# A layer of attention and RG-LRU on eight cores: small matmuls grouped by shape, some loads asked for later, w_out laid out by load

## The chip, the cores and the metric

The kernel runs on the eight cores of one Trainium2 chip. Each core works on its own prompt stream and two of the sixteen running streams; the cores exchange nothing. The time is that of the slowest core, in device microseconds, as the median over several executions.

A core has TensorE for matmuls (PE in the profile, its weight loads PEld), VectorE (DVE), ScalarE (ACT), GpSimd (POOL) and SyncE (SP). Here POOL computes nothing; it asks for those loads that turn float32 into bfloat16 on the way. SP asks for the other transfers. Each engine works through its own instructions in the order written, and waits on semaphores.

## The reference

One layer: an input projection, attention in a band of chunks beside a linear recurrence, gates, an output projection, a residual and a layer norm.

```python
z = jnp.einsum('btd,de->bte', x, w_in) + b_in              # D_MODEL 2048 -> D_IN 4608
q, k, v, g_attn, x_lru, g_lru = jnp.split(z, SPLIT_POINTS, axis=-1)
# attention: 16 query heads, 4 key/value heads of 64; chunks of 64 frames see two chunks back
s = jnp.einsum('bnqhgd,bnkhd->bnhgqk', q, k) * (HEAD_DIM ** -0.5) - slopes * dist
m = jnp.maximum(jnp.max(s, axis=-1, keepdims=True), sink)
e = jnp.exp(s - m)
p = e / (jnp.sum(e, axis=-1, keepdims=True) + jnp.exp(sink - m))
o_attn = jnp.einsum('bnhgqk,bnkhd->bnqhgd', p, v)
# recurrence: conv of width 4, then gates r, i from 64x64 blocks
xc = conv_b + sum(conv_in[:, j:j + T] * conv_w[j] for j in range(CONV_WIDTH))
a = jnp.exp(-LRU_C * r * softplus(-lam))
h = scan(a, sqrt(1 - a * a) * (i * xc))
u = jnp.concatenate([o_attn * silu(g_attn), h * silu(g_lru)], axis=-1)
y = layer_norm(DEEPNORM_ALPHA * x + u @ w_out, ln_g, ln_b)
```

The prompt has 2048 frames per stream, the running streams 32 new frames each, with 128 cached keys and values.

## The kernel before

**Passes.** A core takes its 2048 frames in two passes of 1024; pass 1 also takes the 64 frames of the running streams. x stands transposed in `xT` (16 slices of 128 model columns, L1191). The input projection goes by blocks of 128 output columns: `x0` to `x7` (recurrence input), `g0` to `g7` (its gate), `K0`, `K1`, `q0` to `q7`, `a0` to `a7` (attention gate), and `V`. `BLOCKS` writes the order out. A block is 16 matmuls of 128x512 for each group of 512 frames (L517), with the weights in one of three slots of `wb`, or in `wx` for blocks 3 and 4 of pass 0. In pass 0 the first three blocks run together, slice by slice, as `xT` lands (L499).

**Order.** `steps_in` puts everything else between the half groups of the projection: the 14 steps of each recurrence block (`L`) and the steps `A` and `B` of the attention units. All engines go through the same list. A unit is one chunk of 64 frames and one half `j` of the heads. Step A(n) has the values of unit n-2 (L659) and the scores of unit n (L609). Step B(n) has `turn` of unit n-1, the transposes of the probabilities (L626 to L634), and `o_turn` of unit n-2 (L671). Between them VectorE adds the bias and takes the maximum (L1019, L1024), ScalarE exponentiates (L852), VectorE moves the transposed probabilities from PSUM to `PTs` (L1053) and normalizes (L1035 to L1041). VectorE also does the convolution (L951), the scan (L984) and the gates.

**Shapes in a unit.** A unit has 192 keys, so the probabilities of each of its four head pairs `w` are transposed in two parts, 128 keys wide (the profile's form 128\*128, L629 and L632) and 64 keys wide (form 128\*64, L630 and L634; L626 and L627 for the running streams). The values come in the same two parts, over 128 and over 64 rows, added up in PSUM. Units 0 and 1 of each half in pass 0 have no frames ahead of them, and only one part. The loop over `w` is outside and the parts are inside.

**Loads.** POOL's queue begins with `identb` (L1193), the first halves of the first three blocks' weights (L1195), `xT` 0 to 7, the second halves (L1199), `xT` 8 to 15, blocks 3 and 4 into `wx` (L1187), the recurrence's gate weights `wg` (L1211) and the v weights `wv` (L1212). From there each weight block waits until the block that had its slot is done (`ip_done`). SP's queue begins with nine small tables (`c_const`, L1247), the cached keys and values copied from DRAM to DRAM (L1249, L1250), the v bias `bv` and the attention's `bias` (L1259, L1262). TensorE waits for `identb`, for all nine tables and for `init_d`, the clearing of PSUM (L1082), ahead of its first matmul; VectorE waits for the tables ahead of that clearing.

**Output projection.** At the end of a pass each 128 frames take 16 matmuls of 128x512 for each of four column groups: eight against `woB` (the recurrence's rows of w_out), eight against `woA` (the attention's rows). `woA` lies over the recurrence's buffers, so its four loads (L1232), one for each column group, wait for the last recurrence block and the last gate; in pass 0 the first weights and `xT` of pass 1 follow on the same queue. The layer norm's buffers `yy`, `lng`, `lnb` lie over `wg`, `bias`, `wv` and QT, so in pass 1 these wait until the last y is stored.

## Time and profile before

| what | us |
|---|---|
| median of 3 executions | 1190.5 |
| lowest, highest | 1185.71, 1191.11 |
| the profiled execution, its own time | 1188.01 |
| its span on the slowest core (core 7) | 1187.0 |
| spans of the eight cores | 1165.6 to 1187.0 |

The profile is of core 7. A line of the timeline has the start, the time from the first instruction's start to the last one's end, the engine, the source line, what is written from what, and how many; in brackets stands how long the engine was idle ahead of it and what released it. Durations of neighbouring matmuls overlap, so what one costs in a row is the distance between starts. A form such as 128\*64 gives the rows and columns of the weights in the array. "Software" is the DMA queue that POOL feeds, "hardware" the one that SP feeds; megabytes are those written, and a load that casts reads twice as many.

### The profile page before, as it was taken

To read this page: it belongs to the slowest core of one execution; us is meant where nothing else is said; L and a number is where in the kernel's file an instruction comes from. 1 tells how busy PE (TensorE), PEld (TensorE's weight loads), DVE (VectorE), ACT (ScalarE), POOL (GpSimd) and SP (SyncE) were. 2 spreads that over 40 slices of the span, in tenths; PEclk is the share of its full clock that TensorE was granted. 3 is DMA by queue.
4 is the path that set the end of the run, shared out by engine and by line. 5 is a ranking of instruction groups with operands and counts; after the bars stand their busy time and mean duration, and the time that the engine had idled before them with its cause. 6 is when DMAs were issued, how large, how long until landed. Compare 5 with 4: busy or idle time off the path is not lost.

```text
span 1187.0 us, 17330 instructions; the slowest of 8 cores (1165.6 to 1187.0 us)
## 1 busy us (share of the span) xinstructions
PE 1020.6 (86%) x5928; PEld 494.6 (42%) x5928; DVE 618.3 (52%) x1147; ACT 464.5 (39%) x810; POOL 69.2 (6%) x128
## 2 busy tenths in 40 slices
PE   2799989899988884999698989988888898879994
PEld 0246434444443431444344644444444443434442
DVE  2044565756667430655433537474656676615556
ACT  0154546465453600221335254636353544402111
POOL 4000000000000040000100000000000000000000
PEclk9899989999899997999999989999888889899998
DMA  9955445223222179965843122222221112296332
GB/s 144 158 101 89 73 76 84 41 49 54 36 37 36 25 124 186 241 182 173 188 82 57 26 43 37 36 37 36 37 36 31 32 29 36 36 179 247 144 124 89
DMA packets 33869, 103.06 MB, mean 87 GB/s; under 512 B 5292, under 2 KB 14508, under 8 KB 28280
## 3 DMA queue, kind: packets, MB, share of 16 engines
q0 software_dynamic: 25792, 60.33, 32.6%
q1 hardware_dynamic: 7992, 41.62, 10.1%
q8 instruction: 50, 0.82, 0.3%
q14 instruction: 35, 0.29, 0.1%
HBM read 144.53 MB, written 18.14 MB: 137 GB/s over the span
## 4 chain that ended last, share of the span: by engine, by line
PE 60%; DVE 11%; DMA 11%; issue 8%; ACT 7%; POOL 1%; DVEq 1%; ACTq 0%; POOLq 0%; SPq 0%
PE p_PS L517 31%; PE p_PS L679 16%; DMA s_woA<-wout 6%; PE p_PS L659 4%; DMA s_wx<-win 4%; PE p_PS L530 2%; DVE s_nmx L1024 1%; DVE s_ssc L1019 1%; DMA s_wb<-win 1%; PE p_PS L609 1%; ACT s_gbuf L795 1%; ACT s_P L852 1%; ACT s_tA L793 1%; DVE s_PTs L1053 1%; DVE s_ii L981 1%
## 5 line engine op out<-in xcount | busy, mean ns | idle before, releaser
L517 PE MATMUL p_PS<-s_xT,s_wb 128*128 128x512 bf16 (+1 forms) x2560 | 519.3, 359 | 21.8 <-ACT s_gbuf L795 8.1
L517 PEld LDWEIGHTS p_PS<-s_xT,s_wb 128*128 128x128 bf16 x2560 | 215.0, 103 | 265.9 <-issue 77.0
L679 PE MATMUL p_PS<-s_woA,s_uT 128*128 128x512 bf16 (+1 forms) x544 | 133.4, 393 | 21.7 <-DMA s_woA<-wout 21.7
L679 PE MATMUL p_PS<-s_woB,s_uT 128*128 128x512 bf16 (+1 forms) x544 | 126.2, 379 | 3.7 <-ACT p_PS L884 2.6
L852 ACT ACTIVATE s_P<-s_ssc,s_negm 128x193 bf16<-128x193 f32 (+3 forms) x272 | 99.9, 443 | 61.8 <-DVE s_negm L1026 56.9
L884 ACT ACTIVATE p_PS<-s_yy,s_lnst 128x2048 f32<-128x2048 f32 (+1 forms) x17 | 33.5, 1971 | 229.9 <-DVE s_lnst L1172 229.9
L1166 DVE SCALAR_TENSOR_TENSOR s_yy<-s_yy,p_PS 128x512 f32<-128x512 f32 (+1 forms) x68 | 45.3, 683 | 134.2 <-PE p_PS L679 126.7
L659 PE MATMUL p_PS<-s_V,s_PTs 128*128 128x65 bf16 (+1 forms) x496 | 70.8, 204 | 33.0 <-DVE s_PTs L1053 32.9
L679 PEld LDWEIGHTS p_PS<-s_woA,s_uT 128*128 128x128 bf16 (+1 forms) x544 | 54.8, 101 | 91.5 <-issue 32.6
L793 ACT ACTIVATE s_tA<-p_PS,s_bth 128x512 f32<-128x512 f32 (+1 forms) x80 | 48.8, 610 | 111.0 <-PE p_PS L517 110.9
L898 DVE SCALAR_TENSOR_TENSOR s_gbuf<-s_tA,s_gbuf 128x512 f32<-128x512 f32 (+1 forms) x40 | 23.9, 599 | 116.1 <-ACT s_gbuf L795 116.1
L679 PEld LDWEIGHTS p_PS<-s_woB,s_uT 128*128 128x128 bf16 (+1 forms) x544 | 53.3, 99 | 68.2 <-issue 5.5
L783 ACT ACTIVATE s_xl<-p_PS,s_bt 128x512 f32<-128x512 f32 x32 | 21.7, 685 | 147.6 <-PE p_PS L517 100.9
L659 PEld LDWEIGHTS p_PS<-s_V,s_PTs 128*128 128x128 bf16 (+1 forms) x496 | 46.5, 95 | 74.7 <-issue 52.8
L1187 POOL DMA_DIRECT2D s_wb<-win x63 | 33.4, 531 | 751.0 <-PE p_PS L517 696.7
L1024 DVE TENSOR_REDUCE s_nmx<-s_ssc 128x4 f32<-128x768 f32 (+2 forms) x68 | 62.7, 922 | 7.0
L1019 DVE TENSOR_TENSOR s_ssc<-p_PS,s_bias 128x768 f32<-128x768 f32 (+2 forms) x68 | 62.4, 917 | 7.0 <-PE p_PS L609 6.9
L951 DVE SCALAR_TENSOR_TENSOR s_xc<-s_xl,s_cw,s_xc 128x1024 f32<-128x1024 f32 (+1 forms) x48 | 63.3, 1319 | 3.2 <-issue 0.3
L1053 DVE COPY s_PTs<-p_PS 128x1024 bf16<-128x1024 bf16 x68 | 46.7, 687 | 32.8 <-PE p_PS L630 16.0
L499 PE MATMUL p_PS<-s_xT,s_wb 128*128 128x512 bf16 x96 | 25.5, 432 | 30.0 <-DVE p_PS L1082 23.6
L780 ACT ACTIVATE s_QT<-p_PS,s_bt 128x512 bf16<-128x512 f32 (+1 forms) x40 | 24.1, 611 | 61.5 <-PE p_PS L517 61.2
L1035 DVE TENSOR_TENSOR s_den<-p_PS,s_P 128x4 f32<-128x4 f32 x68 | 10.7, 157 | 63.3 <-PE p_PS L659 63.1
(142 smaller groups left out, 1018.1 us busy)
## 6 DMA issues: line engine op xcount, KB each, us to landing
s_wb<-win POOLq DMA_DIRECT2D x63, 512.0 KB, 5.6
s_yy<-xp SPq DMA_DIRECT2D x16, 1024.0 KB, 9.9
yp<-s_yy SPq DMA_DIRECT2D x16, 1024.0 KB, 5.1
s_woA<-wout POOLq DMA_DIRECT2D x8, 1024.0 KB, 19.3
s_xT<-xt POOLq DMA_DIRECT2D x16, 272.0 KB, 76.4
s_xT<-xt POOLq DMA_DIRECT2D x16, 256.0 KB, 28.5
s_woB<-wout POOLq DMA_DIRECT2D x4, 1024.0 KB, 13.5
s_wv<-wv POOLq DMA_DIRECT2D x2, 1024.0 KB, 34.8
```

The lines of the kernel that those rows point to most:

```text
L517: ins = e.matmul(PS[:, b, 0:hi - lo], lhsT=w[:, k * 128:(k + 1) * 128], rhs=xT[:, k, lo:hi], start=(k == 0), stop=(k == 15))
L659: ins = e.matmul(PS[:, 7, w * 65:(w + 1) * 65], lhsT=PTs[r0:r1, u % 2, col + w * 128:col + (w + 1) * 128], rhs=vt[r0:r1, 2 * j + w // 2, : ...
L679: ins = e.matmul(PS[0:nr, b, :], lhsT=uT[:, k, t * 128:t * 128 + nr], rhs=rhs, start=(k == 8), stop=(k == 7))
L793: t_a.on(e.activation(out=tA[s % 2][:, 0:hi - lo], in_=src, func=AF.Tanh, bias=bih, scale=0.5))
L852: ins = e.activation(out=P[:, u % 2, w, ko_:ko_ + nk + 1], in_=ssc[:, u % 2, w, ko_:ko_ + nk + 1], func=AF.Exp, scale=0.125, bias=negm[:, ...
L884: ysq_a.on(e.activation(out=PS[0:nr, b:b + 4, :].rearrange("p a b -> p (a b)"), in_=yy[0:nr, yb, :], func=AF.Square, bias=lnst[0:nr, yb, 5 ...
L951: lr_d.on(e.scalar_tensor_tensor(out=xc[:, 0:w], in0=xl[:, i:i + w], scalar=cw[:, c, i:i + 1], in1=xc[:, 0:w], op0=ALU.mult, op1=ALU.add))
L1019: k = tt_d.on(e.tensor_tensor(out=here.rearrange("p (h a) k -> p h a k", h=2), in0=PS[:, 3:5, 0:384].rearrange("p h (a k) -> p h a k", a=2 ...
L1024: k = tt_d.on(e.tensor_reduce(out=nmx[:, u % 2, :], in_=here, axis=AX.X, op=ALU.max, negate=True))
L1053: pc_d.on(e.tensor_copy(out=PTs[:, u % 2, :], in_=PS[:, 5, :].bitcast(BF16)))
L1166: n = yev_d.on(e.scalar_tensor_tensor(out=part, in0=part, scalar=ALPHA, in1=PS[0:nr, (t % 2) * 4 + cg, :], op0=ALU.mult, op1=ALU.add, accu ...
L1187: w_in_s[PL.slot[(p, i)]].on(e.dma_start(out=wtile(p, i), in_=win[i]), 16)
```

## The change

1. `turn` and `values`: the loop over the parts is now outside and the one over the four head pairs inside. All four transposes (or value matmuls) of one shape stand in a row, then the four of the other. In `values` only the first matmul of the unit has `start` and only the last has `stop`.
2. TensorE waits for `init_d` alone ahead of its first matmul, and for `identb` ahead of the first `turn`. VectorE waits for the tables behind the clearing of PSUM and of V.
3. POOL asks for `identb` behind blocks 3 and 4. `wg` and `wv` in pass 0 wait until the first three blocks are done; block 5 goes between them. In pass 1 block 3 goes ahead of the wait for the stored y, and blocks 4 and 5 between `wg` and `wv`. SP asks for `bv`, `bias` and the copies of the cache behind the first three blocks too.
4. w_out is given as two arrays. A load of `woA` now reads 16 KB in one piece for each partition and writes 8 KB; before it read eight pieces of 2 KB and wrote eight of 1 KB. The loads of `woB` are what they were.

```diff
-            for w in range(4):
-                if i >= 16:
-                    e.transpose(pt[:, w * 128:(w + 1) * 128], P[:, u % 2, w, 0:128], identb[:])
-                    ins = e.transpose(pt[0:NS, 512 + w * 128:512 + (w + 1) * 128], P[:, u % 2, w, 128:128 + NS], identb[:])
...
+            for k0, r0, r1, col in parts:
+                for w in range(4):
+                    ins = e.transpose(pt[r0:r1, col + w * 128:col + (w + 1) * 128], P[:, u % 2, w, k0:k0 + r1 - r0],
+                                      identb[:])
...
-            for w in range(4):
-                for pi, (vt, r0, r1, col) in enumerate(parts):
+            for pi, (vt, r0, r1, col) in enumerate(parts):
+                for w in range(4):
                     ins = e.matmul(PS[:, 7, w * 65:(w + 1) * 65],
                                    lhsT=PTs[r0:r1, u % 2, col + w * 128:col + (w + 1) * 128],
-                                   rhs=vt[r0:r1, 2 * j + w // 2, :], start=(pi == 0), stop=(pi == len(parts) - 1))
+                                   rhs=vt[r0:r1, 2 * j + w // 2, :], start=(pi == 0 and w == 0),
+                                   stop=(pi == len(parts) - 1 and w == 3))
...
-        e.wait_ge(c_idb.sem, 16)
-        e.wait_ge(c_const.sem, 16 * 9)
         e.wait_ge(init_d.sem, 1)
...
-        e.wait_ge(c_const.sem, 16 * 9)
         init_d.on(e.memset(PS[:, 3:8, :].rearrange("p a b -> p (a b)"), 0.0))
...
         init_d.on(e.memset(epsb[:], LN_EPS))
+        e.wait_ge(c_const.sem, 16 * 9)
...
-        c_idb.on(e.dma_start(out=identb[:], in_=ident_d), 16)
...
         for p in range(2):
-            nxt = 3
+            wload(p, 3)
             if p == 0:
-                wload(0, 3)
                 wload(0, 4)
-                nxt = 5
+                c_idb.on(e.dma_start(out=identb[:], in_=ident_d), 16)
+                e.wait_ge(ip_done.sem, 2 * KOUT)
             else:
                 for s in y_out:
                     e.wait_ge(s.sem, 16 * 2)
             wg_in.on(e.dma_start(out=wg[:].rearrange("p a c e -> p (a c e)"), in_=wg_d), 16)
+            if p == 1:
+                wload(1, 4)
+            wload(p, 5)
             wv_in.on(e.dma_start(out=wv[:].rearrange("p k n -> p (k n)"), in_=wv_d), 16)
...
-                woA_in[cg].on(e.dma_start(out=woA[:, cg, :, :], in_=wo3[:, 0:8, cg * 512:(cg + 1) * 512]), 16)
+                woA_in[cg].on(e.dma_start(out=woA[:, cg, :, :].rearrange("p k n -> p (k n)"), in_=wouta_d[cg]), 16)
...
             if p == 1:
                 for s in y_out:
                     e.wait_ge(s.sem, 16 * 2)
+            else:
+                e.wait_ge(ip_done.sem, 2 * KOUT)
             bv_in.on(e.dma_start(out=bv[:], in_=bv_d), 16)
```

TensorE, before, in pass 0: the end of one unit's `turn` (two of its four pairs), its `o_turn`, then values and scores of other units between half groups.

```order
L632 MATMUL p_PS<-s_identb,s_P 128x128
L634 MATMUL p_PS<-s_identb,s_P 64x128
L632 MATMUL p_PS<-s_identb,s_P 128x128
L634 MATMUL p_PS<-s_identb,s_P 64x128
L671 MATMUL p_PS<-s_identb,s_osb 128x128 x2
L517 MATMUL p_PS<-s_xT,s_wb 128x512 x8
L659 MATMUL p_PS<-s_V,s_PTs 128x65 x8
L609 MATMUL p_PS<-s_KT,s_QT 64x192 x8
```

The same place in the changed program, the whole `turn`.

```order
L636 MATMUL p_PS<-s_identb,s_P 128x128 x4
L636 MATMUL p_PS<-s_identb,s_P 64x128 x4
L675 MATMUL p_PS<-s_identb,s_osb 128x128 x2
L517 MATMUL p_PS<-s_xT,s_wb 128x512 x8
L662 MATMUL p_PS<-s_V,s_PTs 128x65 x8
L609 MATMUL p_PS<-s_KT,s_QT 64x192 x8
```

The eight transposes keep their place and stand in two groups. The eight value matmuls read alike in both lists, since their results have one size; inside them the order of the parts changed in the same way.

POOL's queue, before, from the first load to the weights that wait for a slot (`inproj_group` is the semaphore `ip_done`).

```order
L1193 DMA s_identb<-ident 128x128 [waits barrier_Pool_Activation_PE_DVE_SP_gather]
L1195 DMA s_wb<-win 128x1024 x3
L1191 DMA s_xT<-xt 128x1024 x8
L1199 DMA s_wb<-win 128x1024 x3
L1191 DMA s_xT<-xt 128x1024 x8
L1187 DMA s_wx<-win 128x2048 x2
L1211 DMA s_wg<-wg 128x2048
L1212 DMA s_wv<-wv 128x4096
L1187 DMA s_wb<-win 128x2048 [waits inproj_group] x7
```

The same stretch of the changed program.

```order
L1200 DMA s_wb<-win 128x1024 x3
L1193 DMA s_xT<-xt 128x1024 x8
L1189 DMA s_wx<-win 128x2048 x2
L1207 DMA s_identb<-ident 128x128
L1212 DMA s_wg<-wg 128x2048 [waits inproj_group]
L1189 DMA s_wb<-win 128x2048 [waits inproj_group]
L1216 DMA s_wv<-wv 128x4096
L1189 DMA s_wb<-win 128x2048 [waits inproj_group] x6
```

`identb` went from the first place to one behind `wx`, `wg` got a wait, and block 5 went ahead of `wv`.

POOL's queue between the passes, before: the loads of `xT` for pass 1 and what follows.

```order
L1191 DMA s_xT<-xt 128x1088 x15
L1211 DMA s_wg<-wg 128x2048 [waits y0_stored,y1_stored,y2_stored,y3_stored]
L1212 DMA s_wv<-wv 128x4096
L1216 DMA s_ckst<-ck 128x256 [waits v_ones_set]
L1217 DMA s_Vc<-cv 128x4x64
L1216 DMA s_ckst<-ck 128x256
L1217 DMA s_Vc<-cv 128x4x64
L1187 DMA s_wb<-win 128x2048 [waits inproj_group] x31
```

The same place in the changed program.

```order
L1193 DMA s_xT<-xt 128x1088 x15
L1189 DMA s_wb<-win 128x2048 [waits inproj_group]
L1212 DMA s_wg<-wg 128x2048 [waits y0_stored,y1_stored,y2_stored,y3_stored]
L1189 DMA s_wb<-win 128x2048 [waits inproj_group] x2
L1216 DMA s_wv<-wv 128x4096
L1220 DMA s_ckst<-ck 128x256 [waits v_ones_set]
L1221 DMA s_Vc<-cv 128x4x64
```

Block 3 went ahead of the wait for the stored y, blocks 4 and 5 ahead of `wv` and the cache.

## Rows read from the trace of the kernel before

**Rows 1.** Spans and granted clocks of the cores, the slowest.

```profile
core 7: 1187.0 us, clock 0.939
```

**Rows 2.** The page, part 1: busy us, share of the span, instructions.

```profile
PE 1020.6 (86%) x5928; PEld 494.6 (42%) x5928; DVE 618.3 (52%) x1147; ACT 464.5 (39%) x810; POOL 69.2 (6%) x128
```

**Rows 3.** Who waited for whom: us in total, times, longest us.

```profile
PE p_PS L659 <- DVE s_PTs L1053: 42.1, 22, 5.5
...
PE p_PS L499 <- DVE p_PS L1082: 23.6, 1, 23.6
...
PE p_PS L679 <- DMA s_woA<-wout: 21.7, 5, 11.6
```

**Rows 4.** Timeline of TensorE: start us, us, line, what, count [idle before].

```profile
129.77 0.41 PE L630 MATMUL p_PS<-s_identb,s_P 128*64 128x128 bf16 x4
130.11 3.63 PE L517 MATMUL p_PS<-s_xT,s_wb 128*128 128x512 bf16 x16
133.67 0.29 PE L659 MATMUL p_PS<-s_V,s_PTs 64*128 64x65 bf16 x4
133.90 0.36 PE L609 MATMUL p_PS<-s_KT,s_QT 64*64 64x192 bf16 x8
...
135.93 0.39 PE L632 MATMUL p_PS<-s_identb,s_P 128*128 128x128 bf16 x4
136.15 0.27 PE L671 MATMUL p_PS<-s_identb,s_osb 128*128 128x128 bf16 x2
...
144.35 0.22 PE L629 MATMUL p_PS<-s_identb,s_P 128*128 128x128 bf16 x1
...
145.68 0.28 PE L671 MATMUL p_PS<-s_identb,s_osb 128*128 128x128 bf16 x2
...
147.53 1.14 PE L659 MATMUL p_PS<-s_V,s_PTs 128*128 128x65 bf16 x8
148.60 0.36 PE L609 MATMUL p_PS<-s_KT,s_QT 64*64 64x192 bf16 x8
...
170.36 6.07 PE L517 MATMUL p_PS<-s_xT,s_wb 128*128 128x512 bf16 x16
```

**Rows 5.** Chain that ended last, by line: 120 to 425, then 665 to 1028 us.

```profile
by line: PE p_PS L517 44.1%; issue 10.0%; PE p_PS L659 7.2%; DVE s_ii L981 2.4%; PE p_PS L609 2.2%; DVE s_nmx L1024 2.0%; DVE s_ssc L1019 2.0%; ACT s_P L852 2.0%; PE p_PS L634 1.8%; ACT s_tA L793 1.8%; ACT s_gbuf L795 1.8%; PE p_PS L630 1.6
...
by line: PE p_PS L517 36.8%; issue 12.4%; PE p_PS L659 8.5%; DVE s_nmx L1024 3.2%; DVE s_ssc L1019 3.1%; DVE s_PTs L1053 2.3%; PE p_PS L609 2.3%; ACT s_P L852 2.3%; DVE s_xc L951 1.9%; ACT s_gbuf L795 1.8%; PE p_PS L634 1.7%; DVE s_ii L981 
```

**Rows 6.** Engines by stretch: length, PE, PEld, DVE, ACT, POOL busy, PEclk, DMA, GB/s.

```profile
120.00:425.00 305.00, 274.53 (x1619) 131.50 (x1617) 193.00 (x349) 160.44 (x287) 14.10 (x26) 0.96 0.32 53
665.00:1028.00 363.00, 318.35 (x2143) 158.29 (x2141) 218.57 (x443) 180.65 (x354) 12.51 (x23) 0.91 0.22 36
```

**Rows 7.** Timeline of TensorE in the first 60 us.

```profile
41.86 11.08 PE L499 MATMUL p_PS<-s_xT,s_wb 128*128 128x512 bf16 x42 [5.28 <-DMA s_xT<-xt]
54.04 1.46 PE L499 MATMUL p_PS<-s_xT,s_wb 128*128 128x512 bf16 x6 [1.10 <-DMA s_xT<-xt]
57.42 2.75 PE L517 MATMUL p_PS<-s_xT,s_wx 128*128 128x512 bf16 x12 [1.92 <-DMA s_wx<-win]
```

**Rows 8.** DMA queue (packets, MB, share of 16 engines) in 12:30, 30:42, 60:72 us.

```profile
q0 software_dynamic: 1103, 2.01, 78.5%
...
q0 software_dynamic: 909, 1.66, 103.3%
...
q0 software_dynamic: 443, 1.96, 95.6%
```

**Rows 9.** Timeline of TensorE after x0 to g0 of pass 1.

```profile
594.73 10.52 PE L517 MATMUL p_PS<-s_xT,s_wb 128*128 128x512 bf16 x54 [1.58 <-DMA s_wb<-win]
```

**Rows 10.** DMA queue in 410:424, 105.4:120, 440:452 us.

```profile
q0 software_dynamic: 1040, 1.05, 49.9%
...
q0 software_dynamic: 288, 1.57, 73.2%
...
q0 software_dynamic: 1804, 1.83, 113.0%
```

More of the change, by code:

```diff
@@ L284, in build @@
     sconv_d = din("sconv", [128, 48]); sh_d = din("sh", [128, 16])
-    win = din("win", [NBLK, 128, 2048]); wv_d = din("wv", [128, 4096]); wout_d = din("wout", [128, 32768])
+    win = din("win", [NBLK, 128, 2048]); wv_d = din("wv", [128, 4096]); wouta_d = din("wouta", [4, 128, 4096]); woutb_d = din("woutb", [128, 16384])
     bt_d = din("bt", [128, NBLK]); bv_d = din("bv", [128, 256])
@@ L617, in turn @@
             ko_, nk = keys_of(p, i)
+            if n == 0:
+                e.wait_ge(c_idb.sem, 16)
             if p == 1 and n == 0:
@@ L1217, in prog_pool @@
                     cv_in.on(e.dma_start(out=Vc[:, s, :, 0:64], in_=cv[s].rearrange("t (h d) -> t h d", h=4)), 16)
+            nxt = 6
             while nxt < NBLK:
@@ L1247, in prog_sp @@
             c_const.on(e.dma_start(out=dst, in_=src), 16)
-        for s in range(2):
-            win_out.on(e.dma_start(out=kws[s, 0:96, :], in_=ck[s, 32:128, :]), 16)
-            win_out.on(e.dma_start(out=vws[s, 0:96, :], in_=cv[s, 32:128, :]), 16)
         def rows(p, t, d_p, d_s):
@@ L1258, in prog_sp @@
                     e.wait_ge(s.sem, 16 * 2)
+            else:
+                e.wait_ge(ip_done.sem, 2 * KOUT)
             bv_in.on(e.dma_start(out=bv[:], in_=bv_d), 16)
@@ L1262, in prog_sp @@
             bias_in.on(e.dma_start(out=bias[:].rearrange("p u k -> p (u k)"), in_=bias_d), 16)
+            if p == 0:
+                for s in range(2):
+                    win_out.on(e.dma_start(out=kws[s, 0:96, :], in_=ck[s, 32:128, :]), 16)
+                    win_out.on(e.dma_start(out=vws[s, 0:96, :], in_=cv[s, 32:128, :]), 16)
             if p == 1:
@@ L1382 @@
     order = np.concatenate([_head_cols(0, b) for b in range(8)] + [np.arange(1024, 2048)])
-    wout = np.ascontiguousarray(Wo[order].reshape(16, 128, 2048).transpose(1, 0, 2)).reshape(128, 32768)
+    wo = Wo[order].reshape(16, 128, 2048).transpose(1, 0, 2)
+    wouta = np.ascontiguousarray(wo[:, 0:8].reshape(128, 8, 4, 512).transpose(2, 0, 1, 3)).reshape(4, 128, 4096)
+    woutb = np.ascontiguousarray(wo[:, 8:16]).reshape(128, 16384)
     bvt = np.ascontiguousarray(np.broadcast_to(bi[1280:1536], (128, 256)))
```

20 lines of the change are left out of this document (9 added, 11 removed).

## The prediction

> **What bounds the kernel now.** I read the cores' spans first, then the page's busy shares, then each wait of TensorE, then single instructions. The slowest core takes 1187.0 us of the profiled 1188.01 us, so about 1.0 us lies around the span [rows 1]. TensorE is busy for 86% of the span, VectorE for 52%, ScalarE for 39% [rows 2]: TensorE's instructions are the first place to look for time. Its largest waits are few [rows 3]: 42.1 us for the moved probabilities (22 times), 23.6 us ahead of its first matmul (for the clearing of PSUM), 21.7 us for woA. The change touches all three. I work against 1188.0 us; the median of the three runs is 2.5 us above that, and is added at the end.
>
> **Grouping the small matmuls.** No instruction is added or removed, only their order inside a unit changes, so the price of an order must come from units that have one shape. Such are the first two units of each head half in pass 0. Four transposes of 128*128 take from 135.93 to 136.15 us: 0.22 us. Four of 128*64 take from 129.77 to 130.11: 0.34 us. A unit with both shapes in turns takes from 144.35 to 145.68: 1.33 us [rows 4]. Eight at 0.055 us would be 0.44 us, so each of the eight changes of shape costs (1.33 - 0.44) / 8 = 0.11 us. Grouped it is 0.22 + 0.34 (which holds the change on the way out) + 0.11 (the change on the way in) = 0.67 us, a saving of 0.66 us. Values: four of 64 rows take from 133.67 to 133.90, 0.23 us, eight in turns from 147.53 to 148.60, 1.07 us [rows 4]; a change costs (1.07 - 0.46) / 8 = 0.08 us, grouped is 0.46 + 0.08 = 0.54 us, a saving of 0.53 us. Pass 0 has 32 units, four of them of one shape; pass 1 has 36, all with both: 64 units x 1.19 = 76 us of TensorE's time.
>
> Not all of it lies on the chain that sets the end. In 120 to 425 us values hold 7.2% of the chain, 22.0 us of the 28 x 1.07 + 4 x 0.23 = 30.9 us that they take: 71%. In 665 to 1028 us it is 8.5%, 30.9 of 38.5 us: 80%. Of the transposes L634 has 1.8% of 305 us, 5.5 of the 9.5 us that 14 units' four take at 0.17 us, then 1.7% of 363 us, 6.2 of 10.9 us: 57% in both [rows 5]. That gives 0.53 x (28 x 0.71 + 36 x 0.80) = 25.8 us and 0.66 x 64 x 0.57 = 24.1 us, 50 us together. This is right for a small step only; as TensorE gets shorter, other work becomes late. Late next is VectorE, which does the biased scores, maxima, moved probabilities and the scan in one fixed row: 193.0 of 305 us and 218.6 of 363 us, 63% and 60% [rows 6]. There is room on the whole, but its bursts already stop TensorE 22 times, and behind one of these stops 16 matmuls took 6.07 us against 3.63 us elsewhere [rows 4], at the lower granted clock, 1.2 GHz in place of 2.4. I give a fifth back: **-40 us**. The bounds are -25 (half of 50) and -76 (all of TensorE's saving).
>
> **The start.** TensorE no longer waits for the tables and ident. That by itself frees little: it starts at 23.6 us [rows 3], but waits again until 41.86 and until 54.04 for xT, and until 57.42 for the first block in wx [rows 7]. The loads set the end of this stage. What moves out of their way are bv, bias and the copies of the cache, on SP's queue. With these beside it, in 12 to 30 us, the software queue moved 2.01 MB, 0.112 MB/us; from 30 to 42 us, alone, 1.66 MB, 0.138 MB/us [rows 8]. So 18 x (0.138 - 0.112) = 0.47 MB was lost, 3.4 us at the higher rate. ident's issue ahead of all weights, some 0.7 us, moves behind them. Together **-4 us**; if the two queues don't hinder each other, only 0.7 us. On POOL's queue the gate weights, w5 and the v weights now wait for the first three blocks, near 51 us. They stood behind wx in the same queue anyway. But behind w4 must now land 0.5 MB of wg, 0.5 of w5, 1.0 of wv, 0.5 of w6 and about 1.3 MB of SP's: 3.8 MB, 22 us at the 0.171 MB/us of 60 to 72 us (1.96 MB in 95.6% of 12 us [rows 8]). TensorE does q0, q1 and x1 in this time, 96 matmuls of 0.22 us or 21 us: the cover is just as long, and up to 4 us of the gain can be lost there. Bounds -8 and 0 us. The moved wait for the tables on VectorE stands ahead of work that is first needed when the three blocks are done: at nothing, covered by over 25 us of loads.
>
> **Between the passes.** Before, w3 stood on POOL's queue behind the wait for the stored y and behind wg, wv and four cache loads, and TensorE waited 1.58 us for it [rows 9]. It now goes ahead of that wait, once x0's third group is done. **-1.6 us.** wg's own time of issue is still set by the stored y. wv falls behind g0's third group, with q0, q1, x1, q2, g1 and q3 between it and its use: at nothing, under some 40 us of matmuls. Bounds -2 and +2.
>
> **w_out's rows.** TensorE waits 21.7 us for woA, once for 11.6 us [rows 3]. A woA load alone, in pieces of 1 KB, has 1.05 MB in 49.9% of 14 us, 0.150 MB/us; a woB load, in the form that woA gets now, with a w load beside it, 1.57 MB in 73.2% of 14.6 us, 0.147 [rows 10]. So in quiet there is no gain. Crowded, small pieces run at 1.83 MB in 113% of 12 us, 0.135 MB/us [rows 10], and long ones at the 0.171 above. The three late loads have 3.15 MB: 23.3 against 18.4 us, 4.9 us in each pass, 9.8 us at most. The quiet rows say 0, the crowded ones 9.8; pass 0 is crowded, pass 1 less so, and I take **-4 us**, with bounds +2 and -10. The Trainium skill (DMA: Bandwidth & Descriptors, Specifications) gives 512 B as the least transfer at line rate; by it 1 KB pieces lose nothing, this term is zero and the time 4 us higher. By that rule the quiet rows agree and the crowded ones don't.
>
> The sum is 1188.0 - 40 - 4 - 1.6 - 4 = 1138.4; with 2.5 us up to the median 1140.9. I say **1140 us**.
>
> **Rivals.** (a) The other engines take over: each burst of VectorE absorbs what TensorE has saved since the last, half of the 50 us goes, and the time is 1140 + 15 = 1155. For it: the 22 waits for the moved probabilities [rows 3]. Against: VectorE is idle for more than a third of both stretches [rows 6]. The Trainium skill (TensorEngine Tiling (Array Packing), PSUM Bottleneck) says that emptying PSUM may become the bottleneck once TensorE is faster; this is that case. (b) All 76 us come through, because a shorter turn also feeds VectorE earlier, and VectorE's own waits shrink with it: 1140 - 36 = 1104. Against: the chain's shares of 57 to 80%. (c) The change doesn't do what it says: what costs 0.11 and 0.08 us is not the change of shape but something that grouping keeps, such as eight results in one bank. Then the loads alone gain: 1180 us. Against: the one-shape units, which write the same bank. (d) Slower: TensorE, with less to do, falls to the lower clock more often. Each such stall costs 6.07 - 3.63 = 2.4 us behind it, so it takes 21 more of them to eat the 50 us, and 25 more for 1140 + 60 = 1200. For it: the granted clock is 0.91 in the second stretch and 0.96 in the first [rows 6]. Against: there are 22 waits of that kind now, not all of them with a lower clock behind, and they would have to double.
>
> **How the numbers follow.** Forecast 0.62 (own range 1122 to 1150: the loads' bounds and 32 to 50 us of attention), (a) 0.18, (b) 0.07, (c) 0.07, (d) 0.06. About 0.5%, 6 us, is what a measurement of this kernel can tell from no change. The range holds the forecast and (a) with the loads' bounds, 1112 to 1166, and leaves out (b), (c) and (d), 0.20. Faster by over 0.5% are the forecast, (a), (b) and most of (c): 0.92; same 0.03; slower 0.05.
>
> **What would show it.** Transposes of two shapes in 0.6 to 0.7 us, values in 0.5 to 0.6 us. The two attention stretches about 40 us shorter together, VectorE's share of them near 66%. First matmul near 16 us, first one on wx near 53 us. No wait for w3 between the passes. Waits for woA of 15 to 20 us in all. The forecast is wrong if the waits for the moved probabilities grow from 42 us to over 65, if the steps keep their 1.33 and 1.07 us, or if the granted clock in attention falls under 0.88.

## The result: 1117.8 us, a gain in three parts

| | before | after |
|---|---|---|
| median, us | 1190.8 (4 executions) | 1117.82 (4 executions) |
| profiled execution, its own time | 1188.01 | 1118.29 |
| span of its slowest core | 1187.0 (core 7) | 1117.2 (core 2) |

The ratio of after to before is 0.9383, with a 95% interval of 0.933 to 0.9436: 73 us less (67 to 80). One execution of after, 1199.36 us, had four of its cores at a lower granted clock; the comparison leaves it out. The forecast of 1140 us had the sign right and its range holds the time, and it was 22 us too high.

The spans and clocks of after, four of the lines; they answer to [rows 1]:

```profile
core 0: 1111.5 us, clock 0.954
core 1: 1103.8 us, clock 0.945
core 2: 1117.2 us, clock 0.944
...
die 1 (median of its cores): 1109.1 us, clock 0.944
```

The granted clock is what it was (0.939 on the slowest core before). Part 1 of after's page, as [rows 2], and its DMA total:

```profile
PE 931.9 (83%) x5928; PEld 453.1 (41%) x5928; DVE 616.2 (55%) x1147; ACT 462.0 (41%) x810; POOL 66.5 (6%) x128
...
DMA packets 26701, 103.06 MB, mean 92 GB/s; under 512 B 5292, under 2 KB 6316, under 8 KB 20088
```

TensorE has the same 5928 instructions and is busy for 88.7 us less; VectorE and ScalarE are busy for what they were. So work has left TensorE alone, more of it than the kernel gained. Next, who waited for whom on TensorE in after, as [rows 3]:

```profile
PE p_PS L662 <- DVE s_PTs L1055: 51.4, 24, 5.6
PE p_PS L675 <- DVE s_osb L1043: 35.6, 19, 3.6
PE p_PS L499 <- DMA s_xT<-xt: 26.0, 3, 16.2
...
PE p_PS L517 <- ACT s_xl L785: 6.9, 1, 6.9
PE p_PS L683 <- DMA s_woA<-wouta: 6.2, 3, 3.6
```

The wait for woA fell from 21.7 to 6.2 us. That for the moved probabilities grew from 42.1 to 51.4 us, and a second one on VectorE grew more: `o_turn` waits for the normalized values `osb` for 35.6 us in 19 waits. Before, the same line of the view reads:

```profile
PE p_PS L671 <- DVE s_osb L1041: 13.6, 10, 3.9
```

The two together cost 55.7 us before and 87.0 us after. Part of what TensorE saved has turned into waiting for VectorE.

The steps themselves, in after's timeline of TensorE (columns as in [rows 4]):

```profile
140.57 0.73 PE L636 MATMUL p_PS<-s_identb,s_P 128*128 128x128 bf16 x8
141.23 0.29 PE L675 MATMUL p_PS<-s_identb,s_osb 128*128 128x128 bf16 x2
...
143.38 0.52 PE L662 MATMUL p_PS<-s_V,s_PTs 128*128 128x65 bf16 x8
143.83 0.36 PE L609 MATMUL p_PS<-s_KT,s_QT 64*64 64x192 bf16 x8
144.12 3.63 PE L517 MATMUL p_PS<-s_xT,s_wb 128*128 128x512 bf16 x16
```

From the first transpose to the start of `o_turn` it is 0.66 us (before 1.33), from the first value to the first score 0.45 us (before 1.07). Each unit saves 0.67 + 0.62 us, and 64 units save 83 us, close to the 88.7 us by which TensorE's busy time fell.

Where the time went, by stage. A stage begins with the first matmul of its kind; all are read from the timelines of the slowest core.

| stage | before | after | difference |
|---|---|---|---|
| start to the first matmul on wx | 57.4 | 52.3 | -5.1 |
| to the first one on the v weights | 47.3 | 48.7 | +1.4 |
| attention and recurrence of pass 0, to the first on woB | 321.6 | 299.5 | -22.1 |
| output projection, frames 0 to 255 | 49.3 | 35.5 | -13.8 |
| its rest | 82.9 | 82.9 | 0.0 |
| pass 1, to the v weights | 89.1 | 90.6 | +1.5 |
| attention and recurrence of pass 1 | 389.3 | 362.0 | -27.3 |
| output projection, frames 0 to 255 | 37.7 | 31.8 | -5.9 |
| its rest and the end | 112.4 | 114.0 | +1.6 |
| sum | 1187.0 | 1117.2 | -69.8 |

Attention gave 49 us, the first two tiles of the output projection 20 us, the start and the passage between the passes little. Such a table is one execution on one core: in six kernels with the same grouping and load order (after and five below) the attention stage of pass 0 took 299.5 to 305.8 us and that of pass 1 358.4 to 362.0 us. A stage is known to some 3 us.

The engines by stretch in after, where it does the same kind of work as in [rows 6]:

```profile
120.00:400.00 280.00, 231.51 (x1594) 111.49 (x1593) 192.32 (x348) 158.94 (x286) 13.79 (x26) 0.97 0.34 57
665.00:970.00 305.00, 245.22 (x1930) 122.67 (x1928) 203.62 (x418) 164.00 (x321) 11.16 (x21) 0.91 0.23 39
```

TensorE is down from 90% and 88% to 83% and 80%, VectorE up from 63% and 60% to 69% and 67%. The granted clock is 0.97 and 0.91, where it was 0.96 and 0.91 before.

### The profile page after: what moved, and what is told of

Read it like the earlier page. It is cut to its first block, busy times and chain, and to the rows that moved or that the text cites. A ratio compares the mean times of both kernels' runs of the same rounds, so it can differ in the third digit from the quotient of the medians.

```text
span 1117.2 us, 17332 instructions; the slowest of 8 cores (1103.8 to 1117.2 us)
## 1 busy us (share of the span) xinstructions
PE 931.9 (83%) x5928; PEld 453.1 (41%) x5928; DVE 616.2 (55%) x1147; ACT 462.0 (41%) x810; POOL 66.5 (6%) x128
## 4 chain that ended last, share of the span: by engine, by line
PE 46%; DMA 16%; DVE 15%; ACT 11%; issue 10%; DVEq 1%; POOL 1%; ACTq 0%; SPq 0%; POOLq 0%
PE p_PS L517 27%; PE p_PS L683 9%; DMA yp<-s_yy 6%; DMA s_woA<-wouta 4%; DMA s_xT<-xt 3%; PE p_PS L530 3%; ACT s_P L854 2%; DVE s_nmx L1026 2%; ACT s_tA L795 2%; DVE s_ssc L1021 2%; PE p_PS L662 2%; DMA s_lnb<-lnb 2%; ACT s_gbuf L797 1%; DVE s_xc L953 1%; DVE s_ii L983 1%
## 5 line engine op out<-in xcount | busy, mean ns | idle before, releaser
L517 PE MATMUL p_PS<-s_xT,s_wb 128*128 128x512 bf16 (+1 forms) x2560 | 514.6, 357 | 24.5 <-ACT s_gA L797 7.9
L517 PEld LDWEIGHTS p_PS<-s_xT,s_wb 128*128 128x128 bf16 x2560 | 212.8, 102 | 267.5 <-issue 76.6
L683 PE MATMUL p_PS<-s_woA,s_uT 128*128 128x512 bf16 (+1 forms) x544 | 128.6, 383 | 6.2 <-DMA s_woA<-wouta 6.2
L854 ACT ACTIVATE s_P<-s_ssc,s_negm 128x193 bf16<-128x193 f32 (+3 forms) x272 | 99.8, 443 | 70.0 <-DVE s_negm L1028 69.9
L785 ACT ACTIVATE s_xl<-p_PS,s_bt 128x512 f32<-128x512 f32 x32 | 21.7, 684 | 137.2 <-PE p_PS L517 89.1
L662 PE MATMUL p_PS<-s_V,s_PTs 128*128 128x65 bf16 (+1 forms) x496 | 32.8, 196 | 43.3 <-DVE s_PTs L1055 42.8
L662 PEld LDWEIGHTS p_PS<-s_V,s_PTs 128*128 128x128 bf16 (+1 forms) x496 | 25.3, 98 | 68.5 <-issue 57.9
L675 PE MATMUL p_PS<-s_identb,s_osb 128*128 128x128 bf16 x136 | 19.5, 226 | 35.7 <-DVE s_osb L1043 35.6
L636 PE MATMUL p_PS<-s_identb,s_P 128*128 128x128 bf16 (+1 forms) x528 | 48.7, 224 | 0.1
```

The source lines that it names most:

```text
L517: ins = e.matmul(PS[:, b, 0:hi - lo], lhsT=w[:, k * 128:(k + 1) * 128], rhs=xT[:, k, lo:hi], start=(k == 0), stop=(k == 15))
L636: ins = e.transpose(pt[r0:r1, col + w * 128:col + (w + 1) * 128], P[:, u % 2, w, k0:k0 + r1 - r0], identb[:])
L662: ins = e.matmul(PS[:, 7, w * 65:(w + 1) * 65], lhsT=PTs[r0:r1, u % 2, col + w * 128:col + (w + 1) * 128], rhs=vt[r0:r1, 2 * j + w // 2, : ...
L683: ins = e.matmul(PS[0:nr, b, :], lhsT=uT[:, k, t * 128:t * 128 + nr], rhs=rhs, start=(k == 8), stop=(k == 7))
L854: ins = e.activation(out=P[:, u % 2, w, ko_:ko_ + nk + 1], in_=ssc[:, u % 2, w, ko_:ko_ + nk + 1], func=AF.Exp, scale=0.125, bias=negm[:, ...
```

## Experiments: each part alone

The theory after the result: the gain is the sum of three parts that hardly touch each other, namely grouping (some 45 us), the load order (some 5) and w_out's rows (some 20). The rival: the parts need each other, for instance the shorter transfers of woA only count because TensorE arrives earlier. In what follows a gain in us is (1 - ratio) x 1190 us.

**Grouping alone.** `turn` and `values` of after in the kernel before.

```diff
+            for k0, r0, r1, col in parts:
+                for w in range(4):
+                    ins = e.transpose(pt[r0:r1, col + w * 128:col + (w + 1) * 128], P[:, u % 2, w, k0:k0 + r1 - r0],
...
-            for w in range(4):
-                for pi, (vt, r0, r1, col) in enumerate(parts):
+            for pi, (vt, r0, r1, col) in enumerate(parts):
+                for w in range(4):
```

> Only the order inside turn and values changes. The theory read from the two traces (stages add up): the two stretches from the first v matmul to the first matmul on woB shorten by 22.1 and 27.3 us, so about 49 us less, near 1140; out projection, start and the turn between the passes stay as before (49 us from the first matmul on woB to tile 2 in pass 0). The size in the prediction (a fifth given back): 40 us less, near 1150. Rival, the parts help each other: the attention gains less than 30 us here, because in the changed kernel the earlier loads fed it.

Measured: 1145.36 us, ratio 0.9638 (0.9573 to 0.9703), a gain of 43 us. The attention stages are 304.9 and 360.8 us (before 321.6 and 389.3), 45 us less together.

**The load order alone.** The waits at the start and the order of POOL's and SP's loads; shapes and w_out as before.

```diff
-        e.wait_ge(c_idb.sem, 16)
-        e.wait_ge(c_const.sem, 16 * 9)
         e.wait_ge(init_d.sem, 1)
...
-        c_idb.on(e.dma_start(out=identb[:], in_=ident_d), 16)
...
+                c_idb.on(e.dma_start(out=identb[:], in_=ident_d), 16)
+                e.wait_ge(ip_done.sem, 2 * KOUT)
```

> Only the waits at the start and the order of the loads of POOL and SP change; the small matmuls and w_out are as before. Stages add up: first matmul on wx 5 us earlier, 3.8 us of it left at the first v matmul, 1.5 us lost again between the passes: 2 us less in all, between 1185 and 1192. As the prediction sized it: 5.6 us less. Rival: the wait for the gate weights between the passes (3.2 us in the changed kernel) comes from the late store of y that w_out's faster loads bring, so it is not seen here, and the gain is 4 to 6 us.

Measured: 1185.87 us, ratio 0.995 (0.992 to 0.998), a gain of 6 us (2 to 10).

**w_out alone.**

```diff
-                woA_in[cg].on(e.dma_start(out=woA[:, cg, :, :], in_=wo3[:, 0:8, cg * 512:(cg + 1) * 512]), 16)
+                woA_in[cg].on(e.dma_start(out=woA[:, cg, :, :].rearrange("p k n -> p (k n)"), in_=wouta_d[cg]), 16)
```

> Only w_out's two arrays and the form of woA's loads change. Stages add up: 13.9 us less from woB to tile 2 in pass 0 and 6.0 in pass 1, of which 4.3 is left at the end; 15 to 18 us less in all, near 1174. As the prediction sized it: 4 us less. Rival: most of the 18 us came from the moment at which the other parts let these loads begin, and this kernel alone gains under 8 us.

Measured: 1168.97 us, ratio 0.9817 (0.9747 to 0.9887), a gain of 22 us (13 to 30). The output projection's first two tiles take 34.3 us in pass 0 and 29.9 us in pass 1, against 49.3 and 37.7.

**All but w_out.** After with w_out's old array and old loads.

```diff
-                woA_in[cg].on(e.dma_start(out=woA[:, cg, :, :].rearrange("p k n -> p (k n)"), in_=wouta_d[cg]), 16)
+                woA_in[cg].on(e.dma_start(out=woA[:, cg, :, :], in_=wo3[:, 0:8, cg * 512:(cg + 1) * 512]), 16)
```

> The changed kernel with woA loaded in pieces of 1 KB as before. Stages add up: 15 to 18 us above the changed kernel's 1118, near 1135, with waits for woA of about 20 us. Rival (the parts help each other): under 8 us above it.

Measured: 1136.6 us, ratio 0.9542 (0.9483 to 0.96). w_out's rows are worth 1136.6 - 1117.8 = 18.8 us on top of the rest and 22 us by themselves. The three parts alone add up to 43 + 6 + 22 = 71 us, against 73 us for all. Each of these gains is known to 4 to 8 us, so the sum says only that any help between the parts is within some 13 us. The rival in its strong form falls: w_out's rows gain 22 us (13 to 30) without the rest.

## Experiments: why transposes and values are not alike

The prediction gave the transposes 24 us and the values 26 us. Both were undone in turn.

**The transposes alone.**

```diff
-                if i >= 16:
-                    e.transpose(pt[:, w * 128:(w + 1) * 128], P[:, u % 2, w, 0:128], identb[:])
...
+            for k0, r0, r1, col in parts:
+                for w in range(4):
+                    ins = e.transpose(pt[r0:r1, col + w * 128:col + (w + 1) * 128], P[:, u % 2, w, k0:k0 + r1 - r0],
```

> Only the transposes of turn are grouped; values are as before. By the prediction's prices and shares of the chain, 0.66 us x 64 x 0.57 = 24 us of the 50; scaled to the 45 us that grouping both took, 22 us: near 1168. If all of TensorE's saving came through, 42 us: 1148. Rival, one of the two groupings does all of it: near 1145 or near 1190.

Measured: 1180.63 us, ratio 0.9933 (0.9902 to 0.9965), a gain of 8 us (4 to 12). The step itself has its full saving, as TensorE's timeline of this kernel shows: 0.66 us from the first transpose to `o_turn`, and 1.06 us still for the values.

```profile
151.13 0.73 PE L636 MATMUL p_PS<-s_identb,s_P 128*128 128x128 bf16 x8
151.79 0.28 PE L674 MATMUL p_PS<-s_identb,s_osb 128*128 128x128 bf16 x2
...
153.81 1.13 PE L662 MATMUL p_PS<-s_V,s_PTs 128*128 128x65 bf16 x8
154.87 0.36 PE L609 MATMUL p_PS<-s_KT,s_QT 64*64 64x192 bf16 x8
```

64 x 0.67 = 43 us have left TensorE, and a fifth of them reached the end. The waits of the same kernel:

```profile
PE p_PS L662 <- DVE s_PTs L1056: 50.8, 24, 5.6
PE p_PS L674 <- DVE s_osb L1044: 26.9, 15, 4.6
```

They grew by 8.7 and 13.3 us, 22 of the missing 35 us. In the attention stretches the granted clock is 0.94 and 0.90 where it was 0.96 and 0.91, which makes the matmuls beside them longer: over the two attention stages the projection's matmuls (L517) are busy for 424.7 us where it was 418.8, 6 us more. The last few us aren't accounted for.

**The values alone.** Transposes in turns as before, and in `values`:

```diff
-            for w in range(4):
-                for pi, (vt, r0, r1, col) in enumerate(parts):
+            for pi, (vt, r0, r1, col) in enumerate(parts):
+                for w in range(4):
...
-                                   rhs=vt[r0:r1, 2 * j + w // 2, :], start=(pi == 0), stop=(pi == len(parts) - 1))
+                                   rhs=vt[r0:r1, 2 * j + w // 2, :], start=(pi == 0 and w == 0),
+                                   stop=(pi == len(parts) - 1 and w == 3))
```

> Only the value matmuls are grouped; turn is as before. Grouping both took 45 us, turn alone only 8. If the two simply add, values alone take 37 us: near 1153, more than TensorE saves in them (0.62 us by the changed trace x 64 = 40 us, nearly all of it). By the prediction's chain shares 26 us: near 1165. Rival, the two help each other (each alone leaves the wait that the other removes): values alone take 10 to 20 us, 1170 to 1180.

Measured: 1151.07 us, ratio 0.9723 (0.9696 to 0.9751), a gain of 33 us (30 to 36), of 64 x 0.62 = 40 us that leave TensorE. Its waits:

```profile
PE p_PS L659 <- DVE s_PTs L1054: 42.3, 22, 5.5
PE p_PS L672 <- DVE s_osb L1042: 24.1, 17, 4.5
```

The wait for the probabilities stays at its 42 us, and that for `osb` grows by 10.5. In its timeline `o_turn` waits for `osb` even behind a long `turn`:

```profile
155.88 0.24 PE L630 MATMUL p_PS<-s_identb,s_P 128*64 128x128 bf16 x1
156.93 0.27 PE L672 MATMUL p_PS<-s_identb,s_osb 128*128 128x128 bf16 x2 [0.80 <-DVE s_osb L1042]
```

8 + 33 = 41 us against 43 us for both: these two add up as well. The values are worth four times the transposes, though they save less on TensorE. What this fits: `turn` stands directly ahead of `o_turn`, which needs VectorE's normalized values, so a shorter `turn` arrives earlier at a result that isn't there yet. The values stand ahead of the scores, ahead of which TensorE had no wait for VectorE before, and their earlier end lets VectorE begin to normalize. VectorE's own waits speak for it. Before, it waited far longer for the values than for the transposes:

```profile
DVE s_den L1035 <- PE p_PS L659: 63.1, 34, 6.5
DVE s_PTs L1053 <- PE p_PS L630: 16.0, 11, 4.3
```

With the values alone grouped its wait for them fell to 43.9 us; with the transposes alone it stayed:

```profile
DVE s_den L1036 <- PE p_PS L659: 43.9, 25, 5.0
```

```profile
DVE s_den L1038 <- PE p_PS L662: 63.1, 34, 6.4
```

**`o_turn` elsewhere.** If that picture is all, moving `o_turn` away from behind `turn` should free more. This kernel is after with `o_turn`, and the move behind it, half a unit later, at the head of the next step A.

```diff
                 elif kind == "A":
+                    if st[1] > LAG:
+                        o_turn(p, st[1] - LAG - 1)
...
                 elif kind == "B":
                     if 1 <= st[1] <= nun:
                         turn(p, st[1] - 1)
-                    if st[1] >= LAG:
-                        o_turn(p, st[1] - LAG)
```

> The changed kernel with o_turn and the move behind it one step later: at the head of the next step A, ahead of the values, on TensorE, ScalarE and VectorE alike. If turn's saving is eaten by o_turn's wait for the normalized values right behind it (35.6 us in 19 waits in the changed kernel, 13.6 before), those waits fall under 10 us and the attention shortens by 10 to 25 us: 1093 to 1108. If the wait only moves to the values (for the moved probabilities, 51 us now), it stays within 5 us of 1118.

Measured: 1128.28 us, ratio 0.9519 (0.9499 to 0.9539): slower than after by some 10 us (by the medians) to 16 us (by the ratios), which neither case of the expectation had. Its waits:

```profile
PE p_PS L662 <- DVE s_PTs L1056: 74.8, 28, 5.4
...
PE p_PS L675 <- DVE s_osb L1044: 11.8, 8, 4.3
```

`osb` is down from 35.6 to 11.8 us, and the probabilities up from 51.4 to 74.8: the sum is 86.6 us where it was 87.0. The wait has moved and not shrunk. VectorE takes its work in a fixed row, and the gated move of `o_turn`'s result now stands ahead of the normalizing and the biasing of the next units there. From 110 to 400 us the granted clock is 0.91, against after's 0.97 in the same stretch, which makes the matmuls beside the waits longer; the two stages of attention take 315.6 and 364.9 us. This fits that VectorE's row, and not the place on TensorE, sets when `osb` and the probabilities are there. It isn't shown, since the run moved the step in the rows of all three engines at once. So the picture fits why a shorter `turn` brings little, and it failed as a recipe.

## Experiments: what made woA late

The prediction had 4 us for w_out's rows, and the runs show about 20. Three causes were possible: the size of a piece, the distance in DRAM (of the rows of neighbouring partitions, or of the pieces within a row), or what is queued behind the loads (the weights and `xT` of pass 1).

**Small pieces, rows close together.** After with 8 unused columns behind each 512, so that a load reads pieces of 2 KB again, and a partition's row is 16.25 KB from the next instead of 128 KB. The pieces within a row move together too: they begin 2 KB apart instead of 8 KB.

```diff
-    win = din("win", [NBLK, 128, 2048]); wv_d = din("wv", [128, 4096]); wouta_d = din("wouta", [4, 128, 4096]); woutb_d = din("woutb", [128, 16384])
+    win = din("win", [NBLK, 128, 2048]); wv_d = din("wv", [128, 4096]); wouta_d = din("wouta", [4, 128, 8, 520]); woutb_d = din("woutb", [128, 16384])
...
-                woA_in[cg].on(e.dma_start(out=woA[:, cg, :, :].rearrange("p k n -> p (k n)"), in_=wouta_d[cg]), 16)
+                woA_in[cg].on(e.dma_start(out=woA[:, cg, :, :], in_=wouta_d[cg][:, :, 0:512]), 16)
```

> The changed kernel, but each row of 512 columns in woA's array is followed by 8 unused ones, so a load is again cut in pieces of 1 KB written (2 KB read), while it still reads one narrow stretch of memory. If the size of the pieces is what counts, this runs like the changed kernel without the w_out part, near 1136, with woA waits near 20 us. If it is the addresses (rows 128 KB apart before, pieces 8 KB apart), it stays near 1118 with waits near 6 us.

Measured: 1123.45 us, ratio 0.9461 (0.9426 to 0.9495), with as many packets as before the change, 33869. By the ratios it has 10 of the 19 us that separate the kernel without w_out's part from after, by the medians 13. The first two tiles of the output projection take 40.1 us in pass 0 and 36.8 us in pass 1. TensorE's wait for woA:

```profile
PE p_PS L683 <- DMA s_woA<-wouta: 14.0, 4, 7.3
```

**Small pieces, rows 132 KB apart.** The kernel without w_out's part, with 1024 unused columns at the end of each row, so that only the distance of the partitions' rows changes (`woB`'s too, since it is the same array). The pieces within a row stay 8 KB apart.

```diff
-    win = din("win", [NBLK, 128, 2048]); wv_d = din("wv", [128, 4096]); wout_d = din("wout", [128, 32768])
+    win = din("win", [NBLK, 128, 2048]); wv_d = din("wv", [128, 4096]); wout_d = din("wout", [128, 33792])
```

> The kernel of e4 (grouping and loads, woA in 1 KB pieces from one w_out array), with 1024 unused columns behind each row, so that rows of neighbouring partitions lie 132 KB apart and not 128 KB; pieces of one row stay 8 KB apart. If the distance of 128 KB made woA's loads slow, this gains what the padded kernel did, 13 us, near 1123. If it was the 8 KB between pieces (or their spread over memory), it stays near 1136.

Measured: 1130.89 us, ratio 0.9552 (0.9535 to 0.9569). By the ratio that is no gain over the 0.9542 of rows 128 KB apart; the interval of that one is wide (0.9483 to 0.96), and the kernel before was itself 5 us faster in the series of this run. Its profiled execution, 1124.99 us, was the fastest of five; the others took 1130 to 1132 us. In this profile the same wait is smaller:

```profile
PE p_PS L683 <- DMA s_woA<-wout: 14.0, 4, 4.7
```

It was 22.6 us with 128 KB, and the first two tiles take 41.7 us in pass 0 (50.5), but 37.5 in pass 1 (38.1). So at most part of it is the distance of the rows, and the median doesn't confirm that part.

**Large pieces, rows 128 KB apart.** The missing corner: the changed kernel, with each load's 16 KB contiguous for a partition, in one array with 128 KB per partition. `woB`'s rows go from 64 to 128 KB apart with it.

```diff
-                woA_in[cg].on(e.dma_start(out=woA[:, cg, :, :].rearrange("p k n -> p (k n)"), in_=wouta_d[cg]), 16)
+                woA_in[cg].on(e.dma_start(out=woA[:, cg, :, :].rearrange("p k n -> p (k n)"), in_=wout_d[:, cg * 4096:(cg + 1) * 4096]), 16)
```

> The changed kernel with one thing else: w_out is again a single array of 128 KB per partition row (the attention rows of each load lie contiguous in it, 16 KB per partition), so that the 16 KB pieces of one load lie 128 KB apart instead of 16 KB, and those of the gated rows 128 KB instead of 64 KB. The number of packets stays at 26701. Three kernels are there to compare, all with the same grouping and load order: 2 KB pieces, rows 128 KB apart 1136.6 us (0.954); 2 KB pieces, rows 16.25 KB apart 1123.5 (0.946); 16 KB pieces, rows 16 KB apart 1117.8 (0.938). If the distance between the partitions' rows is what cost the time (A), this kernel loses the larger part again: 1130 +-4 us, ratio 0.948 to 0.955, and TensorE waits 12 to 20 us for woA. If the size of a piece is what cost it (B), it stays at 1118 to 1121, ratio 0.938 to 0.942, with waits for woA of 4 to 8 us. For A: the kernel with rows 132 KB apart had waits for woA of 14.0 instead of 22.6 us. Against A: its ratio was 0.9552, no lower than the 0.9542 of rows 128 KB apart.

Measured: 1114.55 us, ratio 0.9416 (0.9384 to 0.9448), the same as after within the error. Its wait and, from the view of the tile woA, the time from issue to landing:

```profile
PE p_PS L683 <- DMA s_woA<-wout: 4.5, 2, 4.1
...
DMA to landing us min/median/max: 7.5/14.9/24.1
```

In after the landing times, and in the kernel without w_out's part, which is like the kernel before here:

```profile
DMA to landing us min/median/max: 8.8/16.4/24.6
```

```profile
DMA to landing us min/median/max: 8.2/18.5/39.2
```

Large pieces get the whole gain at both distances tried. Theory A of this run falls: the distance of the rows by itself isn't what cost the time. Small pieces are late in every layout tried, and how late depends on the layout.

| pieces | rows apart | pieces of a row apart | ratio | woA wait, us | first two tiles, pass 0 and 1, us |
|---|---|---|---|---|---|
| 2 KB | 128 KB | 8 KB | 0.9542 | 22.6 | 50.5, 38.1 |
| 2 KB | 132 KB | 8 KB | 0.9552 | 14.0 | 41.7, 37.5 |
| 2 KB | 16.25 KB | 2 KB | 0.9461 | 14.0 | 40.1, 36.8 |
| 16 KB | 128 KB | one piece | 0.9416 | 4.5 | 34.7, 30.4 |
| 16 KB | 16 KB | one piece | 0.9383 | 6.2 | 35.5, 31.8 |

The last column says most, since these stages repeat in all kernels of this document. The seven with 2 KB pieces in rows of 128 KB (before among them) have 47.1 to 55.6 us in pass 0 and 36.2 to 38.3 in pass 1, the five with 16 KB pieces 33.0 to 35.5 and 29.9 to 31.9. The padded kernel lies between the groups in pass 0 and with the small pieces in pass 1. So the size of the pieces alone is worth some 10 us of the 20, and with small pieces the layout has the other half, all of it in pass 0. Whether that half is the distance of the rows or of the pieces within a row stays open.

**What is queued behind.** The kernel before, and after, with pass 1's `xT` held on POOL's queue until woA, the layer norm's tables and the next rows of x have landed.

```diff
                 e.wait_ge(ip_done.sem, PL.ip_end[0])
+                e.wait_ge(woA_in[3].sem, 16)
+                e.wait_ge(ln_in.sem, 32)
+                e.wait_ge(xr_in[3].sem, 16)
                 for k in range(16):
                     xload(1, k)
```

> The kernel before with the same hold of xT for pass 1. If the crowd behind woA on the same queue makes the 11.6 us wait (pass 0 waits 15.6 us for woA, pass 1, with nothing behind, 5.9 us), pass 0's waits fall to about 6 us and the time by 8 to 10 us, near 1181. If the 1 KB pieces alone set it, under 3 us.

> The changed kernel with the 16 loads of xT for pass 1 held on POOL's queue until woA, lng, lnb and the x rows of tile 3 have landed. If these loads are what makes lng, lnb and x late in the changed kernel (VectorE waits 40 us for x, the last y is stored 4.6 us later after TensorE's last matmul than before), those waits fall under 10 us, and wg goes out about 5 us earlier: 1110 to 1114. If the ring of four y buffers sets it, nothing changes: 1118. If xT then lands too late for pass 1, TensorE waits there and it is slower.

Measured: before with the hold 1185.82 us, ratio 0.998 (0.9952 to 1.0008), woA's wait 21.7 us as without it; after with the hold 1117.43 us, ratio 0.9391 (0.934 to 0.9443), wait 6.1 us. So pass 1's `xT` behind the loads isn't the cause. The three weight blocks that follow woA as well weren't held. But in pass 1 nothing follows, and small pieces still cost 4 to 8 us there. The second of these runs was also to explain why, in after, VectorE waits 40.3 us for rows of x where it was 7.4 us before:

```profile
DVE s_yy L1168 <- DMA s_yy<-xp: 40.3, 5, 15.4
```

With the hold it is 39.8 us, so that isn't `xT` either. What fits: each of the four buffers `yy` must be stored before its next rows are asked for, and with woA early VectorE gets there before them. In the five kernels with 16 KB pieces this wait is 30 to 42 us, in the others under 29; no run tests it by itself. It costs TensorE nothing: the rest of pass 0's output projection takes 82.9 us in both kernels.

## Why the prediction was right, and where it wasn't

**The shapes.** Right, and the base of the rest. The price read from one-shape units, 0.11 and 0.08 us for each change, gave 0.67 and 0.54 us for the grouped steps; they take 0.66 and 0.45. The values' saving was a little under-sized (0.53 against 0.62 us), which is 6 us over 64 units. Rival (c) is refuted by each kernel with either loop exchanged. In `values` the grouping also changed `start` and `stop`, and that isn't where the time went: four value matmuls of one shape take 0.22 us in after, with one `start` for the four, and took 0.23 us with one each [rows 4].

```profile
129.89 0.29 PE L662 MATMUL p_PS<-s_V,s_PTs 64*128 64x65 bf16 x4
130.11 0.36 PE L609 MATMUL p_PS<-s_KT,s_QT 64*64 64x192 bf16 x8
```

It also parts the two matmuls that add into the same place of PSUM, and no run tells this from the change of shape. The transposes add nothing up, and have the same price or more. The Trainium skill (TensorEngine Tiling (Array Packing), Key Properties) says that a change of tiling mode drains TensorE. The trace agrees as far as it goes: each change of form costs some 0.1 us, while the eight score matmuls, which change their place in the array but not their form, take 0.29 us (143.83 to 144.12). The drain itself isn't seen in it.

**The share on the chain.** The sum came true and its parts didn't, so that it came true is in part luck: one was too high by 16 us and the other too low by 7. The chain's shares gave 25.8 us for the values and 24.1 us for the transposes. Alone they brought 33 and 8 us. The step that failed is "of the transposes L634 has 1.8% of 305 us ... 57% in both": the chain says where the time stands now, not what comes of it if that step is shorter. Nearly all of the values' 40 us came through, a fifth of the transposes' 43. The order gives a hint, with the reason argued above and not shown: `turn` is followed by a step that needs VectorE (`o_turn`), and the wait for `osb` was on the list already with 13.6 us in 10 waits, but the prediction named the wait for the probabilities alone.

**A fifth given back.** Too large: forecast -40 of the chain's 50 us, measured -43 (the grouping alone, by its ratio) to -47 (the attention stages of the six kernels, on average). Of TensorE's 83 us almost half is lost, but the chain's 50 us already had most of that in, and only 3 to 7 us more are given back, not 10.

**The start.** Forecast -4, with bounds -8 and 0. Measured by the load order alone: 6 us (2 to 10), and in after's stages 3.7 us up to the v weights. Over all kernels of this document the v weights are reached at 105.0 us on average with the old order (six kernels, 100.3 to 108.3) and at 99.8 us with the new one (eight, 97.7 to 101.8). The reading of the queue holds: in 12 to 30 us the software queue moved 2.01 MB before and 2.52 MB after, 0.51 MB more where 0.47 was forecast.

```profile
q0 software_dynamic: 1386, 2.52, 104.0%
q1 hardware_dynamic: 544, 0.04, 4.2%
```

First matmul and first one on wx stand where the prediction looked for them, and TensorE still waits for xT in between:

```profile
16.19 8.70 PE L499 MATMUL p_PS<-s_xT,s_wb 128*128 128x512 bf16 x30 [16.19 <-DMA s_xT<-xt]
```

**Between the passes.** Forecast -1.6, bounds -2 and +2. The wait for w3 is gone as forecast, and in after another has come, 3.20 us for `wg`, whose issue the stored y sets:

```profile
550.39 1.01 PE L574 MATMUL p_PS<-s_xcb,s_wg 128*128 128x512 bf16 x2 [3.20 <-DMA s_wg<-wg]
```

After's stage is 1.5 us longer (90.6 against 89.1). Of the six other kernels with grouping and the same load order four have 85.8 to 86.4 us and two 88.4 and 89.4. One execution doesn't settle 2 us. Leaving out the two kernels that hold `xT`, this stage averages 89.3 us with the old order (five kernels, 87.3 to 92.5) and 87.0 us with the new one (seven, 85.7 to 90.6). So the term was about right, and after is the worst case of it.

**w_out's rows.** This is the term that was mis-sized: -4, with -10 as its end, and 19 to 22 us measured. The step that failed is "The quiet rows say 0, the crowded ones 9.8". It priced the loads by rates, 0.135 and 0.171 MB/us, over the bytes of three loads. What counts is when the last landing of a load comes: at worst 39 us after its issue in small pieces, 24.6 in large ones. In 30 us from the start of the output projection the two kernels moved nearly the same bytes, before, from 425 us, and after, from 401 us:

```profile
q0 software_dynamic: 3048, 3.26, 83.1%
```

```profile
q0 software_dynamic: 524, 3.52, 75.6%
```

And a wait costs more than its length. Behind one of 3.64 us, 16 matmuls took 5.30 us against 3.61 us for the 16 before it, at the lower of the two clock levels, 1.2 GHz, for a part of it (the granted clock over these 5.3 us was 0.68). The waits for woA shrank by 15.5 us and the two stages by 19.7.

```profile
422.07 3.61 PE L683 MATMUL p_PS<-s_woA,s_uT 128*128 128x512 bf16 x16 [0.72 <-DMA s_woA<-wouta]
429.32 5.30 PE L683 MATMUL p_PS<-s_woA,s_uT 128*128 128x512 bf16 x16 [3.64 <-DMA s_woA<-wouta]
```

The Trainium skill (DMA: Bandwidth & Descriptors, Specifications) gives 512 B as the least transfer at line rate. By it this part would have been worth nothing. The loads in quiet agree [rows 10]. For the loads just ahead of their use the measurement decides against it: pieces of 1 KB written cost 19 us against pieces of 8 KB, and some 10 us where the layout is close.

**The rivals.** (a), that other engines absorb it, holds for the transposes (35 of 43 us) and not for the whole. (b), that everything comes through, nearly holds for the values (33 of 40 us) and not for the whole. (d) is refuted: nothing is slower, the granted clock in the attention stretches is 0.97 and 0.91, and the waits for the probabilities didn't reach the 65 us that the prediction had set as its mark.

**The 22 us between forecast and time.** About 15 are w_out's term (-4 against -19 or more), 3 to 7 the attention, 2 the start, and 3 the step from the profiled execution to the median, which was +2.5 us before and is -0.5 us after. The passage between the passes, 3 us longer in after than forecast, goes the other way. These make 20 to 24 us, where 22 are to be explained; the rest is within what a stage or a ratio can be known to.

## What to carry to other kernels

Matmuls that change the shape of the array from one to the next pay for each change; where the order is free, group them by shape, and price the change from a place in the same trace that has one shape only. A share of the chain doesn't tell what a saving brings. Look what stands behind it in the program, and for which of your results the other engine waits: here the saving ahead of a step that waits for VectorE brought a fifth, and the one in a step whose result VectorE waited for brought four fifths. For loads just ahead of their use, give each partition one long contiguous piece, and judge by the latest landing and not by the rate. All eight cores make these loads here, and no run has fewer.
